# A hybrid decoder step on one core: the drains of TensorE at the ends of weight units give way to waits on semaphores that its last products raise, and ScalarE loads one table set by hand

## The chip, the cores and the metric

The kernel runs on one core of one Trainium2 chip. The metric is the device time of one execution in microseconds (us). The kernel before was timed in three runs: 2507.61, 2511.21 and 2513.68 us, a median of 2511.21.

## What is computed

One inference step of a two-layer decoder on 512 prompt tokens and 64 sample tokens (8 sequences of 8), all in fp32. A layer has two mixers in parallel, retention and a state-space scan, and a mixture of experts behind them:

```
h = rmsnorm(x, ln1_g);  proj = h @ w_in        # q k v rg z xbc dt g_ret g_ssd
ret_y = (silu(rg) * groupnorm(retention(rotary(q), rotary(k), v))) @ w_ret_out
xs, B, C = silu(causal_conv4(xbc));  y = ssd(xs, softplus(dt), B, C) + d_skip * xs
ssd_y = (rmsnorm(y * silu(z)) * ssd_norm_g) @ w_ssd_out
x = x + (sigmoid(g_ret) * ret_y + sigmoid(g_ssd) * ssd_y) @ w_o
t = rmsnorm(x, ln2_g)                          # top group of 4, then its top 2 of 4 experts
x = x + sum over the 2 experts of weight * (silu(t @ w_gate[e]) * (t @ w_up[e])) @ w_down[e]
```

Retention and scan run in chunks of 128 tokens and give their states back beside the output. D_MODEL is 1024, an expert has 512 features, and there are 16 experts.

## The kernel before

**Tiles and units.** The 576 tokens are five token tiles, four of 128 and the sample tile of 64 (t = 4, SAMPLE). The dense weights of a layer are cut into 19 units of up to 1024 x 512 (2 MB) in the order q, k, v, rg, x0, x1, x2, z0, z1, gr0, ro0, gr1, ro1, gs0, so0, gs1, so1, wo0, wo1 (list UNITS). They go through a ring of three slots in SBUF, unit i in slot i modulo 3. The experts follow in the same slots: gate weights in the slot after so1, up in that after wo0, down in that after wo1.

**Who loads.** SyncE (`sp`) issues all weight loads, in program order, in one queue with the state loads and stores. For each load it waits until the slot has been read. Each slot has a semaphore `slot_used`, and TensorE raises it.

**How the end of a unit is told.** TensorE's helper `done(name)` (L588 to L590) writes a drain at the end of a unit and lets the drain raise the semaphore:

```python
W.drain().then_inc(slot_used[ring_slot(name)[0]], 1)
```

TensorE's next instructions stand behind the drain, which waits for all products before it. Nineteen drains a layer come from `done`. In the expert loop there are two a tile: L931 behind the up product and L943 behind the down product. The gate product raises its slot's semaphore itself (L929). A PSUM bank has semaphores of its own: class `Bank` counts `full` up with the last product of a group (`filled`), and the count that belongs to a group's key is kept in `plan`.

**The stages of a layer** (times of layer 0 in the profile): norm and transposes; q, k with rotation (to 91 us); retention, five token tiles (to 204); x units, convolution and silu on VectorE (to 313); the scan, five token tiles with z0 and z1 between (to 494); gates gr, gs and branches ro, so, 32 groups each in turn, mixed by VectorE (to 704); wo with the second norm and the router products (to 777); the routing on VectorE and the scatter of rows by indirect DMAs of GpSimd (to 824); 16 expert tiles of 128 rows (to 1218); the gather, the sum, and the norm for the next layer (to 1265).

**The expert loop.** TensorE's order in a turn is gate and up product of tile j (`gate_up_mm`), transposes of the rows of tile j+1 (`turn_rows`, L915), down product of tile j-1 (`down_mm`, L941), transposes of the activations of tile j (`turn_act`, L951). ScalarE computes the exponential (L1165), copies the turned activations (L1171) and the outputs (L1177) and issues the store. VectorE makes the silu product (L1645 to L1653) and copies the turned rows (`copy_rows`, L1660). SyncE's order is gate and up load of tile j+1, rows of tile j+2, down load of tile j. The down load of tile 0 so stands behind the gate and up loads of tile 1.

**The tables of ScalarE.** Its functions are exponential, logarithm, square and copy. A reciprocal square root is an exponential of a logarithm (`rsq`, L1011 to L1015; `input_sums`, L994 to L1004), refined by VectorE. The loads of the function tables are placed automatically, ahead of each function whose table isn't the one that is in.

Of the kernel before, what the change touches and what calls it, by code (L numbers as in the profile page):

```python
# [21 lines left out]
SAMPLE = NT - 1  # L22
# [182 lines left out]
def build(nc, plan, x_p, x_s, state_ret, state_ssm, state_conv, w_dense, vectors, w_gate, w_up, w_down, lnf_g,  # L205
# [5 lines left out]
    with ExitStack() as ctx:  # L211
# [3 lines left out]
        def sem(name):  # L215
            return ctx.enter_context(nc.semaphore(name))
# [130 lines left out]
        slot_loaded = [sem(f"slot_loaded{i}") for i in range(RING)]  # L347
        slot_used = [sem(f"slot_used{i}") for i in range(RING)]
        engines_done, layer_cleared, aside = sem("engines_done"), sem("layer_cleared"), sem("aside")
# [9 lines left out]
        out_stored = [sem(f"out_stored{s}") for s in range(2)]  # L359
        x_T, x_Tc, gate_up, sig_e, acted, act_T, act_Tc, down_ok, out_ok = (  # L360
            sem(n) for n in ("rows_turned", "rows_copied", "gate_up_done", "expo_done", "acted", "act_turned", "act_copied",
# [3 lines left out]
        LATE = ("slots", "dve_step", "rows_ready", "combined", "next_sq", "next_var", "next_ln", "next_rs")  # L365
        loop_sems = xrow_in + out_stored + [x_T, x_Tc, gate_up, sig_e, acted, act_T, act_Tc, down_ok, out_ok, moe_chain]

# [17 lines left out]

        def unit_done(ins, name):
            ins.then_inc(slot_used[ring_slot(name)[0]], 1)

# [11 lines left out]
        def _(sp):  # L400
# [4 lines left out]
            with sp.Fori(0, DEPTH) as L:  # L405
                for s in range(RING):
                    sp.sem_inc(slot_used[s], 1)
                def unit(name):
                    s, n = ring_slot(name)
                    sp.wait_ge(slot_used[s], n + 1)  # L410
                    n = unit_rows(name) // P * UNITS[UNIT_NO[name]][2]
                    dst = ring[:, s, 0:n]
                    src = w_dense[L, UNIT_AT[name]:UNIT_AT[name] + P * n].rearrange("(p n) -> p n", p=P)
                    sp.dma_start(dst, src).then_inc(slot_loaded[s], 16)
# [55 lines left out]
                def load_expert(which, e_no, j):  # L470
                    sp.wait_ge(slot_used[MOE_SLOT[which]], j + (PHASE_USES[which] + 1))
                    m = (w_gate, w_up, w_down)[which]
                    sp.dma_start(ring[:, MOE_SLOT[which], :], m[L, e_no]).then_inc(slot_loaded[MOE_SLOT[which]], 16)
# [4 lines left out]
                def load_tiles(first, count, expert):  # L478

                    def pair(j, e):  # L480
                        load_expert(0, e, j)
                        load_expert(1, e, j)

                    pair(first, expert(first))
                    signal("rows_ready").wait(sp, "all")
                    load_rows(first, 0, first - 1 if first else None)
                    load_rows(first + 1, 1, first if first else None)
                    if first == 0:
                        with sp.Fori(0, (count - 2) // 2) as t2:
                            for s in range(2):  # L490
                                j = t2 * 2 + (first + s)
                                pair(j + 1, j + 1)
                                load_rows(j + 2, s, j + 1)
                                load_expert(2, j, j)
                        peeled = range(first + count - 2, first + count)
                    else:
                        peeled = range(first, first + count)
                    for j in peeled:
                        if j + 1 < first + count:
                            pair(j + 1, expert(j + 1))  # L500
                        if j + 2 < first + count:
                            load_rows(j + 2, j % 2, j + 1)
                        load_expert(2, expert(j), j)

# [21 lines left out]
                sp.sem_inc(aside, 1)  # L526
                for s in late + loop_sems + slot_loaded + slot_used:
                    sp.sem_clear(s)
# [9 lines left out]
        def _(pe):  # L538
# [48 lines left out]

            def done(name):  # L588

                W.drain().then_inc(slot_used[ring_slot(name)[0]], 1)  # L590

            with pe.Fori(0, DEPTH) as L:
# [7 lines left out]
                for u, name in enumerate(("q", "k")):  # L600
                    need_unit(pe, name)
                    for cc in range(4):
                        for half in range(2):
                            for h in range(2):
                                banks[2 + h].wait_freed(pe, ("hT", NT - 1 if half else 2, h))
                            fmajor(name, cc, half, g % 2, ("qk", g))
                            g += 1
                    done(name)

                need_unit(pe, "v")  # L610
                need_unit(pe, "rg")
                for t in range(NT):
# [7 lines left out]
                    if t < SAMPLE:  # L620
                        tmajor("v", t, 0, ("v", t))
                        tmajor("rg", t, 1, ("rg", t))
                    else:
                        sample_pair(("v", "rg"), (("v", t), ("rg", t)), (0, 1))
                        done("v")
                        done("rg")
                    banks[4].wait_freed(pe, ("scores", t))
# [57 lines left out]
                for name, n_cc in (("x0", 4), ("x1", 4), ("x2", 2)):  # L685
                    need_unit(pe, name)
                    for cc in range(n_cc):
# [9 lines left out]
                        g += 1  # L697
                    done(name)
                    if name == "x1":
# [16 lines left out]
                for t in range(NT):  # L716
# [88 lines left out]
                    if t + 1 == SAMPLE:  # L805
                        sample_pair(("z0", "z1"), (("z", t + 1, 0), ("z", t + 1, 1)), (0, 1))
                        done("z0")
                        done("z1")
                    if t == SAMPLE - 1:
# [4 lines left out]
                def gate(g):  # L814
# [5 lines left out]
                    if c % 4 == 3 and half == 1:  # L820
                        done(name)

                def branch(g):
# [10 lines left out]
                    if c % 4 == 3 and half == 1:  # L834
                        done(name)

# [30 lines left out]
                for t in range(NT):  # L867
# [8 lines left out]
                    if t:  # L876
                        route(t - 1)
                done("wo0")
                done("wo1")
                turn_xn(SAMPLE)  # L880
# [37 lines left out]
                def gate_up_mm(s, j):  # L918
# [72 lines left out]
        def _(act):  # L991
            a = nc.scalar

            def input_sums(name, ready):  # L994
# [862 lines left out]
```

## Time and profile before

| of the profiled execution | value |
|---|---|
| its own time / its span | 2515.42 us / 2513.4 us |
| median of the three runs | 2511.21 us |
| TensorE products, weight loads | 2190.6 us (87%), 1291.4 us (51%) |
| VectorE / ScalarE / GpSimd | 1129.3 us (45%) / 395.5 us (16%) / 190.1 us (8%) |
| mean granted clock of TensorE | 0.920 |
| mean DMA rate | 151 GB/s |

The profile shows one execution. A line like "L927 PE MATMUL" is the group of all products issued by line 927; PE is TensorE, PEld its weight loads, DVE VectorE, ACT ScalarE, POOL GpSimd, and SPq, PEq the queues of SyncE and TensorE. Each fp32 product of the program appears as two MATMUL instructions. The ends of products are modelled, and neighbours overlap in the model. The granted clock is 1.00 at 2.4 GHz and 0.50 at 1.2 GHz. Drains and semaphore instructions do not count as busy time.

### The profile page before, as it was taken

What the parts mean: (1) busy time and instruction counts of PE and PEld (TensorE: products, weight loads), DVE (VectorE), ACT (ScalarE), POOL (GpSimd) and SP (SyncE); (2) the same over time, 40 slices, a digit from 0 to 9 for tenths busy, and PEclk for the clock granted to TensorE, in tenths of its full rate; (3) what the DMA queues carried; (4) which work ended last, traced back from release to release, by engine and by line L of the source; (5) the groups of instructions that cost most, each with busy time, mean ns of one, the idle gap of its engine ahead of it and who ended that gap; (6) DMA issues with size and microseconds to landing.
All of it is one profiled execution on the core that took longest, in us unless ns stands there. A gap on an engine that the chain in (4) does not pass through costs nothing.

```text
span 2513.4 us, 20974 instructions
## 1 busy us (share of the span) xinstructions
PE 2190.6 (87%) x7874; PEld 1291.4 (51%) x7874; DVE 1129.3 (45%) x1701; ACT 395.5 (16%) x861; POOL 190.1 (8%) x208
## 2 busy tenths in 40 slices
PE   6989898899994799999289898989999938999981
PEld 5656654577752344444066475545777424444430
DVE  3476967644323222332234778766443232232223
ACT  2211232200011000101112122331000210010011
POOL 0420022100001000000100101210000010000001
PEclk9998988799997899999699898888999969999995
DMA  6842100112112588887350121010131036888863
GB/s 248 246 131 101 70 1 8 81 51 101 67 67 95 219 320 319 320 321 267 126 217 34 78 78 70 0 55 34 58 127 67 34 126 259 319 314 323 320 242 131
DMA packets 44587, 379.82 MB, mean 151 GB/s; under 512 B 4838, under 2 KB 5094, under 8 KB 26316
## 3 DMA queue, kind: packets, MB, share of 16 engines
q1 hardware_dynamic: 30028, 326.13, 34.9%
q0 software_dynamic: 9856, 35.66, 4.6%
q10 hardware_dynamic: 4608, 16.78, 1.6%
q8 instruction: 58, 0.95, 0.2%
q14 instruction: 37, 0.30, 0.0%
HBM read 319.29 MB, written 59.26 MB: 151 GB/s over the span
## 4 chain that ended last, share of the span: by engine, by line
PE 48%; issue 19%; DVE 13%; PEld 11%; DMA 3%; ACT 2%; POOL 2%; PEldq 1%; POOLq 0%; SPq 0%; DVEq 0%; ACTq 0%
PE psum L561 23%; PE psum L572 12%; PEld psum L927 7%; PEld psum L941 3%; DVE arena L1413 3%; DVE arena L1403 2%; PE psum L755 2%; PE psum L551 2%; PE psum L927 1%; PE psum L583 1%; PE psum L741 1%; PE psum L801 1%; PEld psum L915 1%; PE psum L941 1%; PEldq L943 1%
## 5 line engine op out<-in xcount | busy, mean ns | idle before, releaser
L561 PE MATMUL psum<-arena,ring 128*128 128x288 f32 x2944 | 731.5, 411 | 2.6 <-issue 1.1
L561 PEld LDWEIGHTS psum<-arena,ring 128*128 128x128 f32 x2944 | 563.1, 192 | 169.0 <-issue 13.6
L927 PE MATMUL psum<-ring,arena 128*128 128x512 f32 x1024 | 454.3, 602 | 3.3 <-DVE arena L1660 2.8
L572 PE MATMUL psum<-ring,arena 128*128 128x512 f32 x768 | 337.4, 595 | 2.6 <-DVE arena L1534 2.6
L927 PEld LDWEIGHTS psum<-ring,arena 128*128 128x128 f32 x1024 | 195.3, 193 | 241.7 <-issue 238.1
L941 PE MATMUL psum<-ring,arena 128*128 128x512 f32 x512 | 229.6, 602 | 16.8 <-DMA ring<-in_w_down 16.3
L572 PEld LDWEIGHTS psum<-ring,arena 128*128 128x128 f32 x768 | 144.3, 191 | 183.6 <-issue 183.6
L1645 DVE TENSOR_SCALAR arena<-arena 128x512 f32<-128x512 f32 x32 | 13.6, 426 | 498.4 <-ACT arena L1165 498.4
L941 PEld LDWEIGHTS psum<-ring,arena 128*128 128x128 f32 x512 | 96.5, 194 | 128.5 <-issue 128.5
L551 PE MATMUL psum<-const,arena 128*128 128x128 f32 (+4 forms) x512 | 74.7, 295 | 97.0 <-DVE arena L1257 65.1
L1526 DVE RECIPROCAL arena<-arena 128x288 f32<-128x288 f32 x64 | 125.0, 1953 | 2.2
L551 PEld LDWEIGHTS psum<-const,arena 128*128 128x128 f32 (+4 forms) x512 | 60.8, 152 | 126.5 <-DVE arena L1257 65.9
L1647 DVE RECIPROCAL arena<-arena 128x512 f32<-128x512 f32 x32 | 107.3, 3353 | 1.1
L1165 ACT ACTIVATE arena<-psum 128x512 f32<-128x512 f32 x32 | 19.1, 598 | 476.4 <-PE psum L927 476.4
L915 PE MATMUL psum<-const,arena 128*128 128x128 f32 x256 | 35.8, 285 | 62.2 <-DMA arena<-slot_in 52.7
L1136 ACT ACTIVATE arena<-psum 128x288 f32<-128x288 f32 x64 | 26.0, 410 | 385.3 <-PE psum L561 385.3
L1785 POOL DMA_INDIRECT arena<-slot_out,slot_i x20 | 23.0, 1148 | 813.2 <-issue 813.2
L1532 DVE TENSOR_TENSOR arena<-arena,psum 128x288 f32<-128x288 f32 x32 | 14.5, 454 | 143.6 <-PE psum L561 143.6
L1413 DVE RECIPROCAL arena<-arena 128x576 f32<-128x576 f32 x20 | 75.1, 3753 | 0.7
L1177 ACT COPY arena<-psum 128x512 f32<-128x512 f32 x64 | 34.4, 589 | 259.9 <-PE psum L941 259.9
L1660 DVE TENSOR_TENSOR arena<-psum,small 128x512 f32<-128x512 f32 x64 | 41.0, 681 | 76.1 <-PE psum L915 76.1
L915 PEld LDWEIGHTS psum<-const,arena 128*128 128x128 f32 x256 | 28.8, 146 | 86.3 <-issue 86.3
(260 smaller groups left out, 1868.1 us busy)
## 6 DMA issues: line engine op xcount, KB each, us to landing
ring<-in_w_dense SPq DMA_DIRECT2D x32, 2048.0 KB, 7.9
ring<-in_w_gate SPq DMA_DIRECT2D x32, 2048.0 KB, 7.7
ring<-in_w_up SPq DMA_DIRECT2D x32, 2048.0 KB, 7.6
ring<-in_w_down SPq DMA_DIRECT2D x32, 2048.0 KB, 8.6
arena<-slot_in SPq DMA_DIRECT2D x32, 512.0 KB, 8.3
slot_out<-arena ACTq DMA_DIRECT2D x32, 512.0 KB, 8.1
slot_in<-zero POOLq DMA_DIRECT2D x24, 512.0 KB, 11.7
out<-arena SPq DMA_DIRECT2D x5, 2048.0 KB, 6.3
```

Of the source, the lines that this page charges most:

```text
L551: last = W.transpose(b.ap[0:m, i * width:i * width + n], src, C("ident", n)[:, 0:n])
L561: last = W.matmul(b.ap[:, 0:HALF], w[:, k, cc * P:cc * P + P], rhs[:, k, half * HALF:(half + 1) * HALF], start=(k == 0), stop=(k == lhs_k ...
L572: last = W.matmul(b.ap[0:rows(t), :], src[:, k, tok(t)], win(name)[:, k, :], start=(k == 0), stop=(k == KD - 1))
L755: last = W.matmul(b.ap[0:n, h * 64:(h + 1) * 64], wl[0:n, hh * n:(hh + 1) * n], xdt[0:n, hh * 64:(hh + 1) * 64], start=True, stop=True)
L915: last = W.transpose(bk[2 + i // 4][:, (i % 4) * P:(i % 4 + 1) * P], xrow[:, s, i * P:(i + 1) * P], C("ident"))
L927: last = W.matmul(bk[which], xsT[:, s, k, :], w[:, k, :], start=(k == 0), stop=(k == KD - 1))
L941: last = W.matmul(bk[4 + 2 * s + h], aT[:, s, k, :], w[:, k, h * 512:(h + 1) * 512], start=(k == 0), stop=(k == 3))
L1403: stt(out[:, 0:SEQ], pr[:, j:j + SEQ], w, out[:, 0:SEQ], ALU.mult, ALU.add)
L1413: step(v.reciprocal(e, e))
L1526: step(v.reciprocal(e, e))
L1647: v.reciprocal(fe, fe).then_inc(moe_chain, 1)
L1660: last = tt(xsT[:, s, 4 * h:4 * h + 4, :], heads(bk[2 + h], 4, P), bc(g2[:, 4 * h:4 * h + 4], P), ALU.mult)
```

## The change

All drains of TensorE in the units and in the expert loop go, and so do the semaphores `slot_used`. For a dense unit the program notes which PSUM bank and which group its last product fills (`last_product`), and SyncE waits for that bank's `full` count ahead of the load that overwrites the slot (`slot_read`). The first three units of a layer need no wait. In the expert loop SyncE waits for the counts of the gate, up and down products, for which `gate_done` is a new semaphore. The down load of tile 0 moves ahead of the wait for the routed rows, and the loop is peeled by two tiles for it. ScalarE loads the set `natural_log_exp_and_others` at its start, and with a load by hand no automatic ones are made.

```diff
+        def last_product(name, bank, key):
+            plan["last", name] = (bank, key)
+
+        def slot_read(eng, no):
+            bank, key = plan.get(("last", UNITS[no][0]), (0, None))
+            banks[bank].wait(eng, key)
...
             with sp.Fori(0, DEPTH) as L:
-                for s in range(RING):
-                    sp.sem_inc(slot_used[s], 1)
                 def unit(name):
                     s, n = ring_slot(name)
-                    sp.wait_ge(slot_used[s], n + 1)
+                    if n:
+                        slot_read(sp, UNIT_NO[name] - RING)
...
                 def load_expert(which, e_no, j):
-                    sp.wait_ge(slot_used[MOE_SLOT[which]], j + (PHASE_USES[which] + 1))
+                    if isinstance(j, int) and j == 0:
+                        slot_read(sp, len(UNITS) - RING + which)
+                    else:
+                        sp.wait_ge((gate_done, gate_up, down_ok)[which], j)
...
                     pair(first, expert(first))
+                    load_expert(2, expert(first), first)
                     signal("rows_ready").wait(sp, "all")
                     load_rows(first, 0, first - 1 if first else None)
                     load_rows(first + 1, 1, first if first else None)
+                    def ahead(j, s, e, e_next, last=False):
+                        pair(j + 1, e_next)
+                        if not last:
+                            load_rows(j + 2, s, j + 1)
+                        if not isinstance(j, int) or j > first:
+                            load_expert(2, e, j)
...
-                for s in late + loop_sems + slot_loaded + slot_used:
+                for s in late + loop_sems + slot_loaded:
                     sp.sem_clear(s)
...
-            def done(name):
-                W.drain().then_inc(slot_used[ring_slot(name)[0]], 1)
...
-                    done(name)
+                    last_product(name, (g - 1) % 2, ("qk", g - 1))
...
-                        if which == 0:
-                            last.then_inc(slot_used[MOE_SLOT[0]], 1)
-                    last.then_inc(gate_up, 1)
-                    W.drain().then_inc(slot_used[MOE_SLOT[1]], 1)
+                        last.then_inc((gate_done, gate_up)[which], 1)
...
                     last.then_inc(down_ok, 1)
-                    W.drain().then_inc(slot_used[MOE_SLOT[2]], 1)
...
+            a.preload_act_table_set("natural_log_exp_and_others")
             act.wait_ge(sums_zeroed, 1)
```

The other calls of `done` (v, rg, x0 to x2, z0, z1, the gates and branches, wo0, wo1) become `last_product` in the same way.

## Rows read from the trace of the kernel before

**Rows 1.** The profile's page: the chain that ended last, by engine.
```profile
PE 48%; issue 19%; DVE 13%; PEld 11%; DMA 3%; ACT 2%; POOL 2%; PEldq 1%; POOLq 0%; SPq 0%; DVEq 0%; ACTq 0%
```
**Rows 2.** Stretches: length, busy us (instructions) of PE, PEld, DVE, ACT, POOL; clock, DMA.
```profile
420.00:494.00 74.00, 62.83 (x289) 35.95 (x288) 49.79 (x67) 20.27 (x48) 8.53 (x7) 0.77 0.19 75
494.00:704.00 210.00, 209.26 (x857) 161.97 (x856) 91.09 (x112) 12.33 (x30) 0.00 (x0) 1.00 0.20 75
...
856.00:1192.00 336.00, 327.46 (x871) 148.23 (x870) 88.99 (x84) 31.93 (x57) 0.00 (x0) 1.00 0.83 306
```
**Rows 3.** Timeline, one expert tile: start, length, engine, line, operation [idle before <-releaser].
```profile
984.58 0.60 ACT L1165 ACTIVATE arena<-psum 128x512 f32<-128x512 f32 x1 [12.28 <-PE psum L927]
...
1004.95 2.74 PE L927 MATMUL psum<-ring,arena 128*128 128x512 f32 x6
...
1007.76 0.33 SPq L473 DMA_DIRECT2D ring<-in_w_up  x1
1007.80 0.60 ACT L1165 ACTIVATE arena<-psum 128x512 f32<-128x512 f32 x1 [12.73 <-PE psum L927]
...
1008.05 1.06 PE L915 MATMUL psum<-const,arena 128*128 128x128 f32 x8 [0.37 <-issue]
...
1013.61 1.28 DVE L1660 TENSOR_TENSOR arena<-psum,small 128x512 f32<-128x512 f32 x2
...
1016.23 0.65 PE L951 MATMUL psum<-const,arena 128*128 128x128 f32 x4 [0.24 <-issue]
```
**Rows 4.** The page's groups: busy us, mean ns of one, idle before.
```profile
L927 PE MATMUL psum<-ring,arena 128*128 128x512 f32 x1024 | 454.3, 602 | 3.3 <-DVE arena L1660 2.8
```
**Rows 5.** Waits of the whole execution: us in total, times, longest us.
```profile
PE psum L915 <- issue: 9.5, 30, 0.4
...
PE psum L951 <- issue: 7.0, 28, 0.3
```
**Rows 6.** The page's DMA issues: count, KB each, median us from issue to landing.
```profile
ring<-in_w_gate SPq DMA_DIRECT2D x32, 2048.0 KB, 7.7
```
**Rows 7.** Timeline behind the units q, k, ro0 (its weight load) and z1.
```profile
59.02 1.21 PE L561 MATMUL psum<-arena,ring 128*128 128x288 f32 x4 [0.26 <-issue]
...
90.67 0.63 PE L551 MATMUL psum<-const,arena 128*128 128x128 f32 x4 [0.37 <-issue]
...
535.47 0.78 PEld L561 LDWEIGHTS psum<-arena,ring 128*128 128x128 f32 x4 [0.56 <-issue]
...
435.97 1.50 PE L551 MATMUL psum<-const,arena 128*128 128x128 f32 x12 [0.38 <-issue]
```
**Rows 8.** Groups by line and form: ScalarE's table loads inside `rsq`.
```profile
L1014 ACT ACT_TABLE_LOAD x30 | 38.5, 1283 | 0.5
L1015 ACT ACT_TABLE_LOAD x30 | 38.5, 1283 | 0.5
```
**Rows 9.** The chain that ended last, in order of time: start us, us, what.
```profile
198.94 1.28 ACT L1015
...
438.67 1.28 ACT L1014
...
780.55 1.28 ACT L1014
782.06 1.28 ACT L1015
...
1251.30 1.28 ACT L1004
```
**Rows 10.** Timeline where TensorE or ScalarE waits next to a norm.
```profile
177.14 1.96 PE L632 MATMUL psum<-arena 64*64 64x128 f32 x8 [4.67 <-DVE arena L1294]
...
382.06 2.28 ACT L1106 ACTIVATE arena<-psum,small 128x128 f32<-128x128 f32 x8 [4.12 <-PE psum L741]
...
493.39 0.68 PE L551 MATMUL psum<-const,arena 64*128 64x64 f32 x8 [0.30 <-DVE arena L1516]
...
1738.04 0.68 PE L551 MATMUL psum<-const,arena 64*128 64x64 f32 x8 [1.39 <-DVE arena L1516]
```

More of the change, by code:

```diff
@@ L347, in build @@
         slot_loaded = [sem(f"slot_loaded{i}") for i in range(RING)]
-        slot_used = [sem(f"slot_used{i}") for i in range(RING)]
         engines_done, layer_cleared, aside = sem("engines_done"), sem("layer_cleared"), sem("aside")
@@ L359, in build @@
         out_stored = [sem(f"out_stored{s}") for s in range(2)]
+        gate_done = sem("gate_done")
         x_T, x_Tc, gate_up, sig_e, acted, act_T, act_Tc, down_ok, out_ok = (
@@ L365, in build @@
         LATE = ("slots", "dve_step", "rows_ready", "combined", "next_sq", "next_var", "next_ln", "next_rs")
-        loop_sems = xrow_in + out_stored + [x_T, x_Tc, gate_up, sig_e, acted, act_T, act_Tc, down_ok, out_ok, moe_chain]
+        loop_sems = xrow_in + out_stored + [x_T, x_Tc, gate_done, gate_up, sig_e, acted, act_T, act_Tc, down_ok, out_ok, moe_chain]
         block = ctx.enter_context(nc.Block())
@@ L384, in need_unit @@
             pe.wait_ge(slot_loaded[s], 16 * (n + 1))
-        def unit_done(ins, name):
-            ins.then_inc(slot_used[ring_slot(name)[0]], 1)
+        def last_product(name, bank, key):
[3 more added lines that the diff above has]
+            banks[bank].wait(eng, key)
         def win(name):
@@ L487, in load_tiles @@
                     load_rows(first + 1, 1, first if first else None)
+                    def ahead(j, s, e, e_next, last=False):
[4 more added lines that the diff above has]
+                            load_expert(2, e, j)
                     if first == 0:
-                        with sp.Fori(0, (count - 2) // 2) as t2:
+                        for s in range(2):
+                            ahead(s, s, s, s + 1)
+                        with sp.Fori(0, (count - 4) // 2) as t2:
                             for s in range(2):
[L491 to L495, printed above, removed]
-                    else:
[L497 to L503, printed above, removed]
+                                j = t2 * 2 + (2 + s)
+                                ahead(j, s, j, j + 1)
+                        ahead(count - 2, 0, count - 2, count - 1, last=True)
+                    else:
+                        for j in range(first, first + count - 1):
+                            ahead(j, j % 2, expert(j), expert(j + 1), last=j == first + count - 2)
+                    load_expert(2, expert(first + count - 1), first + count - 1)
                 load_tiles(0, MAIN, lambda j: j)
@@ L624, in _ @@
                         sample_pair(("v", "rg"), (("v", t), ("rg", t)), (0, 1))
-                        done("v")
-                        done("rg")
+                        last_product("v", 0, ("v", t))
+                        last_product("rg", 1, ("rg", t))
                     banks[4].wait_freed(pe, ("scores", t))
@@ L697, in _ @@
                         g += 1
-                    done(name)
+                    last_product(name, 1, ("x", g - 1, 1))
                     if name == "x1":
@@ L806, in _ @@
                         sample_pair(("z0", "z1"), (("z", t + 1, 0), ("z", t + 1, 1)), (0, 1))
-                        done("z0")
-                        done("z1")
+                        last_product("z0", 0, ("z", t + 1, 0))
+                        last_product("z1", 1, ("z", t + 1, 1))
                     if t == SAMPLE - 1:
@@ L820, in gate @@
                     if c % 4 == 3 and half == 1:
-                        done(name)
+                        last_product(name, g % 2, ("gate", g))
                 def branch(g):
@@ L834, in branch @@
                     if c % 4 == 3 and half == 1:
-                        done(name)
+                        last_product(name, 2 + g % 2, ("branch", g))
                 gate(0)
@@ L877, in _ @@
                         route(t - 1)
-                done("wo0")
-                done("wo1")
+                last_product("wo0", 4 + (2 * SAMPLE) % 4, ("wo", SAMPLE, 0))
+                last_product("wo1", 4 + (2 * SAMPLE + 1) % 4, ("wo", SAMPLE, 1))
                 turn_xn(SAMPLE)
```

## The prediction

> **What bounds the kernel now.** I read the chain of waits first. Half of it is TensorE work and a fifth is "issue", time in which an engine waits for nothing that the profile shows; VectorE has 13% and ScalarE 2% [rows 1]. So a microsecond taken from TensorE's stream counts almost wherever that stream is dense, and a microsecond of ScalarE only at the few places where the chain runs through it. The stages then separate this [rows 2]. From 494 to 704 us (gates and branches) TensorE is busy for 209.26 of 210 us, and from 856 to 1192 us (expert tiles) for 327 of 336 us, both at a granted clock of 1.00: these stages are TensorE's. From 420 to 494 us, around the sample tile of the scan, it is busy for 62.8 of 74 us at a mean of 0.77, so part of it ran at 1.2 GHz: a chain across engines. The second layer repeats the pattern.
>
> **Drains in the expert loop.** One tile takes 23.22 us, from one exponential of ScalarE (984.58) to the next (1007.80) [rows 3]. A product of 512 columns lasts 602 ns in the profile's model [rows 4], but six in a row take 2.74 us [rows 3], so they start (2.74-0.60)/5 = 0.43 us apart and each overlaps its neighbour by 0.17 us. A drain loses that overlap and the idle time behind it: 9.5/30 = 0.32 us ahead of the row transposes (L915) and 7.0/28 = 0.25 us ahead of the activation transposes (L951) [rows 5]. That is 0.49 and 0.42 us, 0.91 us a tile, over both layers 30 x 0.49 + 28 x 0.42 = 26.5 us. The drains that these counts leave out (first and last tiles) stand ahead of a wait for VectorE or for the last down load and are worth nothing. What remains of a boundary without its drain is not shown at these places. If a boundary is like two products in a row [rows 3] all 26.5 us come back; if the idle time is the price of the waits that stand there and only the overlap returns, 58 x 0.17 = 9.9 us. The waits there are satisfied long before and can be taken while products are still in flight, so I am near the upper end and leave 0.05 us at each boundary: **23.6 us**, a tile of 22.4 us.
>
> What is late next in that loop is VectorE. The activation transposes also wait for its two row copies (L1660), which end at 1013.61 + 1.28 = 1014.89, while the transposes start at 1016.23 [rows 3]; 0.91 us earlier is 1015.32, so 0.43 us is left and the whole step fits. The weight loads come after that: the up load issued at 1007.76 [rows 3] lands some 7.7 us later [rows 6], at 1015.5, and is first read after the four transposes of 1016.23 and sixteen products at 0.43 us, at about 1023.6. Of those 8 us the change takes 0.9. The same bytes in a shorter tile raise 306 GB/s [rows 2] by 3.6%, to 317.
>
> **Drains in the dense stages.** Only those on a TensorE-bound stretch count. They are the units gr0 to gs1, seven a layer (the eighth, so1, stands ahead of a wait for the last mix), then q and k, and the pair z0/z1 ahead of the state's transposes: ten a layer, twenty in all. Idle time behind the modelled end is 0.26 us behind q, 0.37 behind k and 0.38 behind z1; behind ro0, one of the seven, the weight load waits 0.56 us [rows 7]. The lower end is 20 x 0.26 = 5.2 us, the upper 20 x 0.56 = 11.2; I take 0.40, as the overlap comes on top of the idle time for the first three while part of the 0.56 is ordinary spacing: **8.0 us**. The drains of v, rg, x0 to x2 and wo0, wo1 I cost at nothing: behind v and rg TensorE waits 4.67 us for VectorE anyway [rows 10], x0 to x2 lie in the convolution where VectorE sets the end, and behind wo0/wo1 TensorE waits for the sample tile's norm.
>
> **The queue of SyncE.** A load is released by the last product's own increment instead of the drain's. Both become visible at that product's end, and the loads have microseconds of slack; nothing. The early down load now stands, with its wait for wo1's last product, ahead of the wait for rows_ready, the row loads and all later loads on SyncE. wo1 ends some 40 us before the rows are ready, so nothing behind it waits. The load that it replaces was hidden as well: nothing. The semaphore instructions that go (three increments and two clears a layer, net) I leave at nothing too.
>
> **Table loads.** Each takes 1283 ns; 30 stand at L1014 (logarithm) and 30 at L1015 (exponential) [rows 8]. Most are hidden. In scan tiles 0 to 2 ScalarE still waits 4.12 us for TensorE after both loads (382.06) [rows 10]; in retention the logarithm's load is done while ScalarE waits for the variance; in the wo stage only the last tile's norm is awaited. The chain holds these [rows 9]: the exponential's load in retention tiles 3 and 4 (198.94 is tile 4's), two at scan tile 3 (438.67), two at the last norm ahead of the router (780.55, 782.06), two at the next layer's input norm (1251.30 is the second). That is eight a layer, sixteen in all, and one ahead of the first product. In retention tile 3 nothing else hides the load: TensorE stands idle 4.67 us for VectorE at 177.14 [rows 10]. So 17 x 1.283 = 21.8 us. At scan tile 4 the pair is worth only what TensorE idles there, 0.30 us in layer 0 and 1.39 us in layer 1 [rows 10]. Sum: **23.5 us**; the lower end, with the first load and one stage a layer covered by something I took for late, is 12 x 1.283 + 1.7 = 17.1. The one load by hand runs while the inputs are on their way.
>
> In the trace a load at 780.55 lasts 1.28 us, and the second follows 1.51 us after the first with the logarithm between them [rows 9], so nothing but the load itself is paid. The Trainium skill, ScalarE: Activation LUTs, section What ACT_TABLE_LOAD costs, says otherwise: 1283 ns and about 1380 ns of drain for each switch. By it those 17 loads would be worth 17 x 2.66 = 45 us; the row speaks against that.
>
> **The sum.** 23.6 + 8.0 + 23.5 = 55.1 us. The profiled execution took 2515.4 us; 2515.4 - 55.1 = 2460.3. It lies 4.2 us above the median of the runs (2511.2), so I forecast a median of **2456 us**. The ends: 9.9 + 5.2 + 17.1 = 32.2 us give 2479, 26.5 + 11.2 + 23.5 = 61.2 us give 2450. The clock adds an unknown of both signs: between 420 and 494 us a mean of 0.77 [rows 2] means that almost half of that time ran at 1.2 GHz; where a wait shrinks the clock may rise earlier or later, some 3 us a layer either way, so 6.
>
> **Rivals.**
> (a) *The expert loop keeps its pace.* VectorE's copies (0.43 us of margin) or a transfer ends the boundary instead of the drain. Then the 23.6 us shrink to 10 us or less: 2470 to 2480. For it: the small margin, and a DMA share of 0.83 [rows 2]. Against: loads have 8 us. 0.14.
> (b) *A switch of tables costs more than its load.* If each held the engine for as long again as the load, unseen by the profile, the 17 bring another 17 x 1.283 = 21.8 us: 2434. Against it, the 1.51 us between two loads, of which load and logarithm fill all [rows 9]. 0.05. (The Trainium skill's drain, named above, is of this kind.)
> (c) *Slower.* Place: the three expert slots. If the transfers, released closer together, got in each other's way and fell below the 306 GB/s of now, the tile would be theirs: 7.34 MB a tile (three loads of 2 MB, rows in and out). The saving elsewhere is 31.5 us; over 30 tiles that allows 1.05 us, so the mechanism decides from a tile of 24.3 us, 302 GB/s, on. At 290 GB/s a tile takes 25.3 us and the kernel 2511 - 31.5 + 30 x 2.1 = 2543. Against it: a load would need 17 us where it takes 7.7 [rows 6]. 0.04.
> (d) *The loads of tables stay*, because the one by hand does not displace them: 2456 + 23.5 = 2480. 0.04.
> (e) *The clock* shifts by more than I allow in the thin stretches: 2440 to 2448, or 2465 to 2475. 0.07.
> The forecast itself, 2448 to 2465: 0.66.
>
> **How the numbers follow.** About 0.2%, 5 us, is what a measurement of this kernel can tell from no change. All cases but (c) are faster by more; I keep 0.03 for (a) and (d) together with a bad clock. Faster 0.93, same 0.03, slower 0.04. A range of 2443 to 2478 holds the forecast, most of (a) and of (e), and leaves out (b), (c), (d) and some tails, under 2 in 10.
>
> **What would show it.** Drains: a tile of 22.4 us; idle time ahead of L915 and L951 near zero and the products' starts across a gate boundary 0.24 us apart. If the activation transposes name L1660 as their releaser, rival (a). Tables: one load in the whole profile, the norm's round trip of VectorE through ScalarE down by 1.28 us in retention and 2.57 elsewhere, the scan tiles 0 to 2 unchanged in length. Wrong would be: tiles at 23 us or more; a TensorE wait for a ring slot; a longer exponential; a scan or convolution that becomes longer or shorter by more than a microsecond.

## The result and the profile after

| | before | after |
|---|---|---|
| median (runs) | 2512.44 us (4) | 2440.42 us (4; 2436.29 to 2444.40) |
| ratio, 95% interval | | 0.9716 [0.9695, 0.9738] |
| span of the profiled execution | 2513.4 us | 2439.5 us |
| mean granted clock | 0.920 | 0.925 |
| one expert tile, mean of TensorE's period | 23.03 us | 21.91 us |
| loads of function tables | 71 | 1 |

The kernel became 72.0 us faster. The forecast was 2456 us (range 2443 to 2478): the right side, but the measured time is 15.6 us shorter and lies 2.6 us below the range.

The page of the changed kernel answers to [rows 1]: the first line is the busy time of each engine, the second the chain that ended last, by engine.
```profile
PE 2165.6 (89%) x7874; PEld 1293.5 (53%) x7874; DVE 1129.1 (46%) x1701; ACT 306.9 (13%) x791; POOL 191.9 (8%) x208
...
PE 78%; DVE 12%; issue 3%; DMA 3%; ACT 2%; POOL 1%; POOLq 0%; SPq 0%; DVEq 0%; ACTq 0%
```
"Issue", time in which an engine waits for nothing that the profile shows, falls from 19% of the chain to 3%. That is not the time of the drains. 16% of the span are some 400 us, and the whole change is worth 72. The kernel with both drains of the expert tile put back (below) has 4%:
```profile
PE 78%; DVE 12%; issue 4%; DMA 3%; ACT 2%; POOL 1%; POOLq 0%; SPq 0%; DVEq 0%; ACTq 0%
```
In the kernel before, the chain runs along the weight loads in the expert tiles (PEld 11%), and what it calls issue there is mostly the 0.24 us between one load and the next (the chain in order of time: start us, us, what):
```profile
1000.42 0.24 issue
1000.66 0.19 PEld psum L927
1000.85 0.24 issue
1001.09 0.19 PEld psum L927
```

The same three stretches as in [rows 2] (sample tile of the scan, gates and branches, expert tiles), in the same columns:
```profile
411.00:484.70 73.70, 65.86 (x297) 37.07 (x296) 52.29 (x71) 16.18 (x48) 8.53 (x7) 0.75 0.19 75
484.70:692.50 207.80, 207.77 (x856) 162.48 (x856) 91.04 (x112) 12.33 (x30) 0.00 (x0) 1.00 0.20 76
836.00:1160.00 324.00, 323.62 (x877) 152.48 (x877) 89.33 (x85) 32.22 (x57) 0.00 (x0) 0.99 0.86 317
```
Gates and branches are one run of TensorE now, 207.77 of 207.80 us, and so are the expert tiles, 323.62 of 324 us, at 317 GB/s instead of 306.

The timeline of TensorE through one expert tile, which answers to [rows 3] (gate and up product L936, row transposes L924, down product L947, activation transposes L956):
```profile
927.11 13.90 PE L936 MATMUL psum<-ring,arena 128*128 128x512 f32 x32
940.85 1.04 PE L924 MATMUL psum<-const,arena 128*128 128x128 f32 x8
941.72 7.03 PE L947 MATMUL psum<-ring,arena 128*128 128x512 f32 x16
948.59 0.60 PE L956 MATMUL psum<-const,arena 128*128 128x128 f32 x4
949.03 13.90 PE L936 MATMUL psum<-ring,arena 128*128 128x512 f32 x32
```
No idle time is left at any boundary. From one gate product to the next it is 949.03 - 927.11 = 21.92 us.

Where the drain's price lies is plainer in the weight loads (PEld), which run ahead of the products. First the kernel before, at an up and at a down boundary:
```profile
938.68 0.86 PEld L915 LDWEIGHTS psum<-const,arena 128*128 128x128 f32 x8 [1.06 <-issue]
...
946.88 0.42 PEld L951 LDWEIGHTS psum<-const,arena 128*128 128x128 f32 x4 [1.07 <-issue]
```
Then the changed kernel at the same two boundaries:
```profile
940.42 0.14 PEld L924 LDWEIGHTS psum<-const,arena 128*128 128x128 f32 x1 [0.24 <-issue]
940.85 0.80 PEld L924 LDWEIGHTS psum<-const,arena 128*128 128x128 f32 x7 [0.29 <-issue]
...
948.27 0.14 PEld L956 LDWEIGHTS psum<-const,arena 128*128 128x128 f32 x1 [0.35 <-DVE arena L1666]
948.59 0.36 PEld L956 LDWEIGHTS psum<-const,arena 128*128 128x128 f32 x3 [0.18 <-issue]
```
Without the drain the first weights of the transposes are loaded 0.24 to 0.35 us behind the load before them, under the last product; with it the load waits 1.06 us, until that product has ended.

Of the tables one load is left (groups by line), and VectorE's wait for the norm's round trip through ScalarE (L1239 before, 77.4 us in 30 waits) shrinks to a fifth (waits: us in total, times, longest):
```profile
L1011 ACT ACT_TABLE_LOAD x1 | 1.3, 1283 | 0.8 <-PEq L1852 0.8
```
```profile
DVE small L1245 <- ACT small L1021: 17.3, 30, 0.6
...
PE psum L641 <- DVE arena L1300: 6.4, 2, 3.2
```
The second line of that view answers to the first row of [rows 10]: in retention TensorE waited 4.67 us for VectorE at most, now 3.2.

### The profile page after: what moved, and what is told of

Its sections match the earlier page's. It is cut to its first block, busy times and chain, and to the rows that moved or that the text cites. A ratio compares the mean times of both kernels' runs of the same rounds, so it can differ in the third digit from the quotient of the medians.

```text
span 2439.5 us, 20774 instructions
## 1 busy us (share of the span) xinstructions
PE 2165.6 (89%) x7874; PEld 1293.5 (53%) x7874; DVE 1129.1 (46%) x1701; ACT 306.9 (13%) x791; POOL 191.9 (8%) x208
## 4 chain that ended last, share of the span: by engine, by line
PE 78%; DVE 12%; issue 3%; DMA 3%; ACT 2%; POOL 1%; POOLq 0%; SPq 0%; DVEq 0%; ACTq 0%
PE psum L574 24%; PE psum L936 18%; PE psum L585 13%; PE psum L947 9%; DVE arena L1419 3%; DVE arena L1409 2%; PE psum L764 2%; PE psum L564 1%; PE psum L924 1%; PE psum L596 1%; PE psum L810 1%; PE psum L750 1%; ACT arena L1112 1%; DVE arena L1475 1%; POOL slot_in L1776 1%
## 5 line engine op out<-in xcount | busy, mean ns | idle before, releaser
L574 PE MATMUL psum<-arena,ring 128*128 128x288 f32 x2944 | 724.0, 409 | 0.0
L936 PE MATMUL psum<-ring,arena 128*128 128x512 f32 x1024 | 455.1, 603 | 2.8 <-DVE arena L1666 2.8
L936 PEld LDWEIGHTS psum<-ring,arena 128*128 128x128 f32 x1024 | 196.1, 194 | 239.4 <-issue 235.9
L947 PE MATMUL psum<-ring,arena 128*128 128x512 f32 x512 | 229.0, 601 | 16.6 <-DMA ring<-in_w_down 16.6
L947 PEld LDWEIGHTS psum<-ring,arena 128*128 128x128 f32 x512 | 96.5, 193 | 127.4 <-issue 127.4
L1791 POOL DMA_INDIRECT arena<-slot_out,slot_i x20 | 23.8, 1189 | 775.5 <-issue 775.5
L924 PE MATMUL psum<-const,arena 128*128 128x128 f32 x256 | 35.0, 282 | 52.4 <-DMA arena<-slot_in 52.4
L1776 POOL DMA_INDIRECT slot_in<-arena,slot_i x20 | 19.4, 968 | 685.9 <-DVE slot_i L1638 680.4
L924 PEld LDWEIGHTS psum<-const,arena 128*128 128x128 f32 x256 | 31.2, 146 | 68.4 <-issue 68.4
```

What stands on the lines that cost most here:

```text
L574: last = W.matmul(b.ap[:, 0:HALF], w[:, k, cc * P:cc * P + P], rhs[:, k, half * HALF:(half + 1) * HALF], start=(k == 0), stop=(k == lhs_k ...
L924: last = W.transpose(bk[2 + i // 4][:, (i % 4) * P:(i % 4 + 1) * P], xrow[:, s, i * P:(i + 1) * P], C("ident"))
L947: last = W.matmul(bk[4 + 2 * s + h], aT[:, s, k, :], w[:, k, h * 512:(h + 1) * 512], start=(k == 0), stop=(k == 3))
L1776: g_.indirect_dma_start(slot_in, bass.IndirectOffsetOnAxis(ap=slot_i[0:n, c * NT + t:c * NT + t + 1], axis=0), xn[0:n, t, :], None).then_i ...
```

## The experiments

All were timed against the kernel before on the same chip; its median there was 2511.8 to 2514.7 us. Differences of single kernels are given against the changed kernel's 2440.4 us; the intervals of the ratios are about 0.0015 wide to either side, some 4 us.

**The two parts alone.** The tables alone are the kernel before with one line:

```diff
+            a.preload_act_table_set("natural_log_exp_and_others")
             act.wait_ge(sums_zeroed, 1)
```

> The kernel before with the one table set loaded by hand, all drains kept. Theory 1 (the prediction's terms): 17 loads of 1.283 us on the path and 1.7 us at scan tile 4, 23.5 us, so about 2489 us (2495 if only 12 loads count). Theory 2 (the stages of the two traces: all that is not gates, q, k and expert tiles is the tables' share, some 34 us): about 2478. Theory 3 (each load holds the engine for as long again as it lasts): 2512.4 - 45 = 2467. All three: one load in the profile, expert tiles and the stretch of gates and branches unchanged.

Measured: 2488.0 us, ratio 0.9908 [0.9893, 0.9922]. The tables are worth 2511.8 - 2488.0 = 23.8 us, theory 1. The norm's round trip is that of the changed kernel (waits of this kernel):
```profile
DVE small L1240 <- ACT small L1016: 17.3, 30, 0.6
```
The expert tiles stay at 23.03 us. One by one, the ten waits in retention fall from 1.86 to 0.58 us and the other twenty from 2.93 to 0.57: 1.28 us where one load went, 2.36 where two went.

The drains alone are the changed kernel without that line.

> The changed kernel without the load by hand: no drains, but tables loaded automatically. Theory 1 (the prediction's terms): drains are worth 23.6 + 8.0 = 31.6 us, so about 2481 us. Theory 2 (the stages): 31.2 us in the expert tiles, 2.1 at q and k, 5.2 at gates and branches, some 39 us, so about 2473. Where the 12 us of the stretch from the last expert tile to the next layer come from is open: if SyncE's semaphore instructions or the transfers give part of it, this kernel shows that stretch shorter than before although it loads tables; if it is tables alone, the stretch is as long as before.

Measured: 2465.0 us, ratio 0.9817 [0.9802, 0.9833]: 46.8 us, more than either theory. 23.8 + 46.8 = 70.5, so the parts add up to the whole, and what was missing from the forecast lies with the drains. The stretch from the last down load to the next layer, 64.9 us before, is 58.1 us here and 61.1 with the tables alone: both take part.

**The drains put back, stage by stage.** In the expert loop, into the changed kernel, raising nothing:

```diff
                         last.then_inc((gate_done, gate_up)[which], 1)
+                    W.drain()
...
                     last.then_inc(down_ok, 1)
+                    W.drain()
```

> The changed kernel with a drain behind the up product and one behind the down product of each expert tile again, which raise nothing and which no load waits for. Theory 1: the two cost 0.91 us a tile less 0.1, 23.6 us in all, so about 2464 us, and tiles of 22.75 us. Theory 2: a drain also costs what the next instructions lose while TensorE's queue starts again, 1.1 us a tile, about 31 us in all: 2471, tiles of 23.0 us. Theory 3: half the gain came from the earlier release of the loads, not from the drains: then this kernel is at about 2455 or below, tiles of 22.5.

Measured: 2475.5 us, ratio 0.9856 [0.9839, 0.9873], tiles of 22.95 us: 35.1 us, above theory 2, with 1.04 us a tile, near its 1.1. Theory 3 falls: no load waits for these drains.

In the dense stages:

```diff
             plan["last", name] = (bank, key)
+            nc.tensor.drain()
```

> The changed kernel with a drain behind each of the 19 dense units of a layer again, which raises nothing. Theory 1: twenty of the 38 count, 0.40 us each: 8.0 us, about 2448 us (5.2 to 11.2 us by the ends of the range). Theory 2 (the stages of the traces): 2.1 us at q and k, 5.2 at gates and branches, 0.4 at z1: about 7.7, the same to this measurement; but the drains of v, rg, x0 to x2, wo0 and wo1 then cost nothing, and retention, convolution and wo stay as long as in the changed kernel. Theory 3: these drains take part in the 3.6 us by which retention became shorter than forecast: then retention grows by some 2 us a layer and the kernel is at 2452 or above.

Measured: 2447.6 us, ratio 0.9746 [0.9730, 0.9762]: 7.2 us, theory 1. The gap behind ro0 of [rows 7] is back to the hundredth (timeline, weight loads):
```profile
526.88 18.24 PEld L575 LDWEIGHTS psum<-arena,ring 128*128 128x128 f32 x76 [0.56 <-issue]
```
Gates and branches grow by 2.5 to 2.7 us a layer, q and k by 1.0; against theory 3, retention grows in one layer by 1.7 us and not in the other.

**The price of one drain.** The same edit behind the up product alone and behind the down product alone:

> The changed kernel with a drain behind the up product of each expert tile alone. Theory 1 (the prediction): 0.49 - 0.05 = 0.44 us a tile, 13 us in 30 tiles: about 2453.5 us, tiles of 22.35. Theory 2 (the two traces with and without both drains, 1.04 us a tile): some 0.5 us a tile, about 2456; the store of the last tile still lands 2.6 us after its issue, since no drain stands behind the last product.

Measured: 2455.9 us, ratio 0.9768 [0.9755, 0.9782], tiles of 22.38: 0.47 us a drain, between the theories, and the last store still lands after 2.6 us.

> The changed kernel with a drain behind the down product of each expert tile alone. Theory 1 (the prediction): 0.42 - 0.05 = 0.37 us a tile, the drains behind the last two tiles worth nothing: 10.4 us, about 2451 us. Theory 2: 0.5 us a tile, 15 us, and the drain behind the last tile of each layer brings another 2 to 3 us a layer, since the code behind the expert loop is then fetched while the last store is under way: about 2460, and the last store takes 4.3 us or more instead of 2.6.

Measured: 2461.1 us, ratio 0.9793 [0.9779, 0.9806], tiles of 22.47: 0.565 us a drain, theory 2, and the last store takes 4.1 and 4.4 us.

A drain in the middle of the gate product:

```diff
                             last = W.matmul(bk[which], xsT[:, s, k, :], w[:, k, :], start=(k == 0), stop=(k == KD - 1))
+                            if which == 0 and k == 3:
+                                W.drain()
```

> The changed kernel with a drain in the middle of the gate product of each expert tile, between its fourth and its fifth step, where no wait, no branch and no other bank follows. 32 drains. Theory 1: the price is that of emptying TensorE's pipeline, wherever the drain stands, 0.4 to 0.5 us: 2453.5 to 2456.5. Theory 2: the price at the tile's boundaries came from what stands behind the drain (waits and the loop's branch, which can be taken early without it): then it is 0.25 us or less here, 2448 or below.

Measured: 2451.5 us, ratio 0.9762 [0.9747, 0.9777]; tiles of 22.26, 0.34 us a drain. It lies between the theories: 0.34 us is the empty pipeline, and the boundaries add 0.13 (up) and 0.22 (down), part of which is the loop's branch (below). The timeline of the weight loads shows it as at the boundaries: one load waits 0.90 us instead of 0.24:
```profile
932.52 0.30 PEld L936 LDWEIGHTS psum<-ring,arena 128*128 128x128 f32 x2 [0.90 <-issue]
```

Two drains one behind the other at each place:

> As the kernel with both drains of the expert tile put back (2475.5 us, tiles of 22.95), but with two drains one behind the other at each place. Theory 1: a drain's price is that TensorE's pipeline runs empty; the second finds it empty and costs no more than some 0.05 us: tiles of 23.05 or less, at most 2479 us. Theory 2: each drain has a price of its own: tiles of 24.0, about 2507 us.

Measured: 2476.0 us, ratio 0.9855 [0.9838, 0.9872], tiles of 23.11: the second drain costs 0.08 us, near theory 1. What costs is emptying the pipeline, once.

Each drain with an increment (`W.drain().then_inc(drained[0], 1)`, and `drained[1]`), as in the kernel before:

> As the kernel with both drains of the expert tile put back (2475.5 us, tiles of 22.95), but each drain raises a semaphore of its own, which nobody waits for. The kernel before has tiles of 23.03. Theory 1: the 0.08 us between the two is the increment on the drain: tiles of 23.03, about 2478 us. Theory 2: it came from the order in which the loads were released: tiles of 22.95, 2475.5 us.

Measured: 2478.2 us, ratio 0.9869 [0.9852, 0.9886], tiles of 23.03, those of the kernel before. Theory 1: 0.04 us for each increment. All drains of the loop are so worth 2478.2 - 2440.4 = 37.8 us.

**The loop's branch.** TensorE's loop of two tiles written out, first without drains:

```diff
-                    with pe.Fori(0, (count - 2) // 2) as t2:
+                    for t2 in range((count - 2) // 2):
```

> The changed kernel with TensorE's expert loop written out, 14 tiles in a row without a branch; in the loop of two tiles every second tile takes 22.00 us instead of 21.83. Theory 1: the 0.17 us are the loop's branch: all tiles 21.83, 2.4 us less in all, about 2438 us. Theory 2: they belong to the order of the waits: tiles unchanged, 2440.5 us. Theory 3: the longer code is fetched over transfers that are busy for over 0.8 of the time, and TensorE waits for it: slower, tiles of 22.0 us or more.

Measured: 2439.1 us, ratio 0.9723 [0.9706, 0.9741], tiles unchanged. Theory 1 rested on a misreading: 21.83 and 22.00 are the distances of ScalarE's exponentials, while TensorE's gate products start every 21.91 us in both kernels. Without a drain the branch costs nothing. The same edit with both drains and their increments:

> As the kernel with both drains put back and an increment on each (2478.2 us, tiles of 23.03), with TensorE's expert loop written out. Theory 1: a drain makes TensorE come to the loop's branch late, and every second gate product pays for it 0.23 us: without the branch all gate products start 0.49 us behind the transposes, tiles of 22.91, about 3.3 us less: 2475. Theory 2: the 0.23 us come from the waits ahead of the gate product: tiles of 23.03, 2478.

Measured: 2468.3 us, ratio 0.9821 [0.9806, 0.9836], tiles of 22.82. Theory 1, and a little more: the medians differ by 9.9 us, 30 tiles explain 6.3, and where the other 3.6 lie is open. The timeline of TensorE shows half of what the branch costs, first in the loop (the kernel with the down drain alone; transposes, then the next gate product):
```profile
927.83 0.65 PE L957 MATMUL psum<-const,arena 128*128 128x128 f32 x4 [0.20 <-issue]
928.55 13.99 PE L936 MATMUL psum<-ring,arena 128*128 128x512 f32 x32
...
950.50 0.65 PE L957 MATMUL psum<-const,arena 128*128 128x128 f32 x4 [0.20 <-issue]
950.99 13.90 PE L936 MATMUL psum<-ring,arena 128*128 128x512 f32 x32
```
then written out:
```profile
928.33 0.63 PE L959 MATMUL psum<-const,arena 128*128 128x128 f32 x4 [0.26 <-issue]
928.80 13.90 PE L937 MATMUL psum<-ring,arena 128*128 128x512 f32 x32
...
951.15 0.63 PE L959 MATMUL psum<-const,arena 128*128 128x128 f32 x4 [0.26 <-issue]
951.61 13.90 PE L937 MATMUL psum<-ring,arena 128*128 128x512 f32 x32
```
In the loop the gate product starts 0.72 us behind the transposes in one tile and 0.49 in the next; written out it is 0.47 and 0.46. With both drains the second product of that tile also starts 0.10 us late, and the row transposes behind its up product 0.11 us. With the drains the loop pays 23.03 - 22.82 = 0.21 us a tile for its branch, and 22.82 - 21.91 = 0.91 us is left for the two drains themselves. That the branch costs this with drains and nothing without them is shown; that it is hidden while products are still in flight is read from it, and no run shows that directly.

**The drain behind the last product.** One drain a layer, where TensorE has nothing left to do:

```diff
                 multiply_tiles(0, MAIN)
+                W.drain()
```

> The changed kernel with one drain a layer, behind the down product of the last expert tile, where TensorE has nothing left to do in that layer. Theory 1 (the prediction costs it at nothing): 2440.5 us, the last store lands 2.6 us after its issue. Theory 2: TensorE comes to the branch behind the loop only when its last product has ended, its code is fetched then (an instruction transfer some 20 us after the issue of the last down load instead of 10), the last store of 512 KB takes 4.3 us or more and the gather starts 2 to 3 us later, twice: about 2445.

Measured: 2444.4 us, ratio 0.9720 [0.9707, 0.9733]. The 3.9 us lie inside the interval, so the time alone doesn't decide; the trace does. These are the transfers between the issue of the last store of layer 0 and the first gather (queues with packets, MB and share of the DMA engines; then the issue with KB and us to landing). Before:
```profile
q8 instruction: 3, 0.05, 4.2%
...
slot_out<-arena ACTq DMA_DIRECT2D x1, 512.0 KB, 5.5
```
after:
```profile
slot_out<-arena ACTq DMA_DIRECT2D x1, 512.0 KB, 2.6
```
and with the one drain:
```profile
q8 instruction: 2, 0.03, 2.6%
...
slot_out<-arena ACTq DMA_DIRECT2D x1, 512.0 KB, 4.4
```
Where a drain stands behind the last product, the first of these packets of code comes 19 to 21 us behind the issue of the last down load, beside the store; without it, 10 to 11 us behind. (In the last kernel below it is 18 us, as that load is issued earlier, and still 6 us ahead of the store.) That holds for both layers of all 14 kernels and of the two compared: with the drain the store lands in 3.7 to 5.6 us, without it in 2.6. With the drain the gather starts 6.27 us behind the store's issue (1185.32 to 1191.59), without it 4.44 (1185.91 to 1190.35); in the kernel before it was 7.37. The page Runtime: NRT & Kernel Launch of the Trainium skill, section Instruction fetch mechanics, says that an engine's code is fetched ahead in sequence in blocks of 16 KiB and that a taken branch out of what is there fetches anew. The trace agrees in size, 0.05 MB in three packets; and behind the loop stands the branch that skips the overflow tiles. That the drain makes the store slow is shown; that it does so through the code beside it is read from their places in time, and no run moved the code alone.

**The early down load.** Back to its old place:

```diff
-                    load_expert(2, expert(first), first)
                     signal("rows_ready").wait(sp, "all")
...
-                        if not isinstance(j, int) or j > first:
-                            load_expert(2, e, j)
+                        load_expert(2, e, j)
```

> The changed kernel with the down load of tile 0 issued where it was before, behind the gate and up loads of tile 1. Theory 1 (the prediction): the early load is worth nothing: 2440.5 us, and the first tiles as long as in the changed kernel. Theory 2: without it the first three loads no longer lie ahead of the rows, the down load competes with the gate and up loads of tile 1 and 2, and the first tile takes some 1 us more, twice: 2442.5.

Measured: 2438.4 us, ratio 0.9699 [0.9686, 0.9712], 2 us less than the changed kernel and inside both intervals. Theory 1: nothing. The first two tiles of layer 0 take 24.04 and 23.57 us against 25.05 and 24.08, so they are not the 1 us longer that theory 2 had.

**A version that is faster than both.** In the changed kernel the chain still holds a wait of TensorE for the last down load. Its last gate product has read another slot long before:

```diff
+                    if first == 0:
+                        sp.wait_ge(gate_done, count)
+                        sp.dma_start(ring[:, MOE_SLOT[0], :], w_down[L, count - 1]).then_inc(slot_loaded[MOE_SLOT[0]], 16)
```

(TensorE reads the last down weights from there, and the counts of the overflow tiles move by one.)

> The changed kernel, with the last down load of each layer put into the slot of the gate weights, which its last gate product has then read, instead of waiting for the down product of the tile before; in the changed kernel TensorE waits 8.3 us for that load, twice, and runs the first part of the product behind it at 1.2 GHz. Theory 1: the wait goes but for some 1.5 us of the copy by ScalarE, and with it some 2 us of slow clock: 14 to 17 us in all, about 2425 us. Theory 2: the gather behind is bound by something else (code that is fetched, the store): half of it or less, 2432 us or above.

Measured: 2419.8 us, ratio 0.9638 [0.9623, 0.9654], 20.6 us less than the changed kernel. The timeline around the last down product, changed kernel:
```profile
1175.81 8.96 PE L947 MATMUL psum<-ring,arena 128*128 128x512 f32 x16 [8.34 <-DMA ring<-in_w_down]
1176.80 0.34 PEld L947 LDWEIGHTS psum<-ring,arena 128*128 128x128 f32 x1 [0.52 <-issue]
...
1179.89 0.19 PEld L947 LDWEIGHTS psum<-ring,arena 128*128 128x128 f32 x1 [0.24 <-issue]
```
and with the load in the other slot:
```profile
1168.06 7.13 PE L959 MATMUL psum<-ring,arena 128*128 128x512 f32 x16 [1.79 <-ACT arena L1189]
```
The wait falls from 8.34 to 1.79 us, and the product from 8.96 to 7.13, since its first part no longer runs at 1.2 GHz (granted clock 0.53 up to 1179.8 us and 1.00 behind, weight loads 0.86 us apart and then 0.43, after TensorE had stood idle; 1.00 throughout with the load in the other slot). That is 8.4 us a layer, 16.8 in all, as theory 1 said. Of the other 3.8 us, 1.2 and 2.0 lie behind the last stores of the two layers, where the gathers stand, whose transfers differ by 1 to 2 us from one execution to the next.

## Why the prediction was wrong

| step | predicted | measured |
|---|---|---|
| drains of the expert loop | 23.6 | 37.8 |
| drains of the dense units | 8.0 | 7.2 |
| early down load, queue of SyncE | 0 | nothing beyond the interval |
| table loads | 23.5 | 23.8 |
| sum | 55.1 | 68.8 (the whole: 72.0) |

**The step that failed is "Drains in the expert loop".** Its mechanism was right and three of its sizes were not.

1. *0.91 us a tile* from idle time and lost overlap was right for the drains by themselves: 0.91 in the written-out loop. But it counted what stands ahead of the transposes only, and not what a drain does further on. Every second tile, the one behind the loop's branch, paid: 0.21 us a tile, 6.3 us in 30 tiles. The rows were there to be read, gate products 0.49 and 0.68 us behind the transposes in turn (below), but [rows 5] list only idle time, and the late weight load did not appear there. The tile of 23.22 us of [rows 3] hid it as well: the distances of ScalarE's exponentials alternate, and one of them isn't the mean (23.03).
2. *0.05 us left at each boundary* was caution without a row: nothing is left, 2.9 us.
3. *The drains that these counts leave out are worth nothing* was wrong for the last tile. TensorE has no work left there, but the code behind the loop came only after the drain, beside the store for which the gather waits, and the store was slower (that the code made it so is argued above, not shown): 3.9 us by the one-drain kernel's median, 1.8 and 1.6 us from store to gather in the two layers of its trace.

The rows of the first point, from the timeline of the kernel before:
```profile
1016.23 0.65 PE L951 MATMUL psum<-const,arena 128*128 128x128 f32 x4 [0.24 <-issue]
1016.72 13.90 PE L927 MATMUL psum<-ring,arena 128*128 128x512 f32 x32
...
1039.05 0.65 PE L951 MATMUL psum<-const,arena 128*128 128x128 f32 x4 [0.24 <-issue]
1039.73 1.55 PE L927 MATMUL psum<-ring,arena 128*128 128x512 f32 x3
```

Together 23.6 + 6.3 + 2.9 + 3.9 = 36.7 of the 37.8 us. The range's upper end, 61.2 us, fell short for the same reason: its 26.5 us for the loop were thought to be all.

**What was late next** stood where the text had it, and with less room. VectorE's row copies end at 860.57 us, the activation transposes start at 860.93: 0.36 us of margin, 0.43 foretold. But the first weight load of those transposes stands ahead of them, and it has no margin (timeline of the changed kernel):
```profile
859.29 1.28 DVE L1666 TENSOR_TENSOR arena<-psum,small 128x512 f32<-128x512 f32 x2
860.62 0.14 PEld L956 LDWEIGHTS psum<-const,arena 128*128 128x128 f32 x1 [0.36 <-DVE arena L1666]
860.93 0.60 PE L956 MATMUL psum<-const,arena 128*128 128x128 f32 x4
```
In all 28 tiles of the loop it starts 0.05 us behind the copies and names them as its releaser; by the prediction's own sign that speaks for rival (a). In the written-out loop it names none but starts 0.12 us behind them, in every tile again. So it may well wait for VectorE. It costs nothing yet: the sixteen down products ahead start at 854.06, and 860.93 - 854.06 = 6.87 us is sixteen times 0.43. Rival (a), that the loop keeps its pace, did not come.

**The dense drains** came out by their own term, 7.2 for 8.0 us: 0.36 us for each of twenty, close to the 0.34 of a drain in the middle of a product.

**The table loads** came out in sum, 23.8 for 23.5, but not at every place. In the traces of the tables alone and of before, the stretch from wo's end to the first expert product lost 2.5 and 2.3 us; the one from the sample tile's z products to the long run of gates, with the pair of loads ahead of scan tile 4 and the pair of tile 4, 3.7 and 4.5 (2.9 and 4.0 foretold). The convolution, which the prediction wanted unchanged to a microsecond, did change: from the first x product to the first of the scan it took 107.69 us in layer 0 and takes 106.02 (105.99 and 106.08 in layer 1). All fourteen kernels with the load by hand have 106.0 to 106.1, the drains alone 107.7 in both layers, so the automatic loads seem to have a part there, which the prediction put at nothing; why layer 1 of the kernel before does not show it stays open. Rival (b) is out: 23.8 us for 17 loads on the path is 1.4 us each, and the norm's round trip lost 1.28 us for one load and 2.36 for two, the load and nothing like as much again. With it falls the 45 us by the Trainium skill (ScalarE: Activation LUTs, section What ACT_TABLE_LOAD costs), which adds 1380 ns of drain to each switch: the measurement decides. Rival (d) is out with one load in the profile, rival (c) with 317 GB/s.

**The clock** (rival e) moved little, 0.920 to 0.925. One sign failed: scan tiles 0 to 3 were to keep their length and take 1.7 and 1.2 us more. The stretch from the end of the convolution to them is 1.2 and 0.6 us shorter, so the two together change by half a microsecond. In tile 0 of layer 0 the state products L764 take 5.99 us where the kernel without the table line has 5.08, at a lower clock for longer. The kernel with the up drain alone has the old lengths at the same tables, so the tables alone don't decide it, and its cause stays open.

**Not settled:** 72.0 - 68.8 = 3.2 us, less than the intervals of the four terms together.

## What to carry to other kernels

Look for explicit drains where the weight loads behind a unit wait about a microsecond instead of a quarter; the share of "issue" in the chain doesn't tell, as it stayed at 4% with the drains of the loop put back. Let the last product raise the semaphore itself: here its count released the slots in place of the drain's. Price a drain by everything that its engine does next, the loop's branch and the code behind the loop among it, even where the engine itself has nothing left to do. And take a period from the engine that sets it, over several turns, not from one pair of rows of another engine.

## What the runs showed of the hardware that was not expected

- A drain of TensorE cost 0.34 us in the middle of a product, 0.47 behind the up product and 0.565 behind the down product in a loop of two tiles; a second one behind it 0.08, and an increment on it 0.04.
- The loop's branch cost nothing without drains (21.91 us a tile with it and without) and 0.43 us a passage with them (two tiles at 23.03 against 22.82).
- An engine's code shows up among the transfers: two or three packets of it, 0.03 to 0.05 MB, lay beside a store of 512 KB that takes 2.6 us alone and took 3.7 to 5.6 there.
